# A hybrid state-space and attention step on one core: TensorE's and VectorE's order inside the state-space steps, and the order of the first matrix products

**Trace summary.** One profiled execution on the slowest core, in us unless ns is written; L12 is line 12 of the kernel. 1 busy time (PEld: TensorE's weight loads), 2 busy tenths in 40 slices (PEclk: granted clock), 3 DMA queues, 4 the chain that ended last, 5 costly groups with the idle time before them and its releaser, 6 DMA issues.

```text
span 1143.8 us, 20121 instructions
## 1 busy us (share of the span) xinstructions
PE 1128.5 (99%) x8136; PEld 1042.2 (91%) x8136; DVE 725.8 (63%) x1186; ACT 567.9 (50%) x1073; POOL 250.0 (22%) x211
## 2 busy tenths in 40 slices
PE   9999999999999999999999999999999999999997
PEld 8999999999779999998889988899889889989986
DVE  6465899997784644554763453574859438626845
ACT  6563676654797533344654242454327415614642
POOL 1056788871110000000000000000044015013203
PEclk9999999999999999999999999999999999999999
DMA  9443345456103543353556103215332323242152
GB/s 216 133 126 93 99 104 164 140 146 179 49 1 96 175 131 93 116 179 107 179 157 216 57 19 123 61 51 171 97 89 74 111 74 83 85 129 63 56 177 83
DMA packets 154140, 128.75 MB, mean 113 GB/s; under 512 B 15712, under 2 KB 127264, under 8 KB 153728
## 3 DMA queue, kind: packets, MB, share of 16 engines
q1 hardware_dynamic: 142560, 114.76, 34.1%
q10 hardware_dynamic: 11488, 12.70, 3.3%
HBM read 110.73 MB, written 16.84 MB: 112 GB/s over the span
## 4 chain that ended last, share of the span: by engine, by line
PE 90%; DVE 6%; ACT 3%; issue 1%; DMA 1%; DVEq 0%; SPq 0%; ACTq 0%
PE gp L2371 29%; PE gp L2771 14%; PE sp L2771 13%; PE gp L3084 6%; PE sp L3084 6%; PE gp L2848 4%; PE gp L2675 3%; PE gp L3037 2%; PE sp L3003 1%; ACT sc L1229 1%; PE sp L2675 1%; PE gp L2397 1%; PE sp L2875 1%; PE sp L2513 1%; PE sp L2501 1%
## 5 line engine op out<-in xcount | busy, mean ns | idle before, releaser
L1637 DVE TENSOR_TENSOR wL<-wraw,wH 128x1024 fp32r<-128x1024 f32 x140 | 180.3, 1290 | 156.1 <-ACT wH L954 153.7
L954 ACT ACTIVATE wH<-wraw 128x1024 fp32r<-128x1024 f32 x140 | 147.6, 1055 | 222.5 <-PE sp L2771 45.6
L2371 PE MATMUL gp<-aH,wH 128*128 128x288 f32 (+2 forms) x800 | 174.5, 300 | 0.0
L2371 PE MATMUL gp<-aH,wL 128*128 128x288 f32 (+2 forms) x800 | 171.9, 297 | 0.0
L2371 PE MATMUL gp<-aL,wH 128*128 128x288 f32 (+2 forms) x800 | 171.9, 297 | 0.0
L901 POOL TENSOR_TENSOR comb<-wraw 128x512 f32<-128x512 f32 x12 | 16.3, 1355 | 648.7 <-DMA wraw<-in_w_ff 582.1
L2371 PEld LDWEIGHTS gp<-aH,wH 128*128 128x128 f32 x800 | 130.0, 190 | 2.1 <-issue 1.6
L2371 PEld LDWEIGHTS gp<-aH,wL 128*128 128x128 f32 x800 | 130.4, 190 | 0.0
L2371 PEld LDWEIGHTS gp<-aL,wH 128*128 128x128 f32 x800 | 130.4, 190 | 0.0
L2771 PE MATMUL gp<-wH,fH 128*128 128x512 f32 x208 | 81.2, 390 | 0.0
L2771 PE MATMUL gp<-wL,fH 128*128 128x512 f32 x208 | 80.9, 389 | 0.0
(11 more groups left out here) (530 smaller groups left out, 2823.5 us busy)
## 6 DMA issues: line engine op xcount, KB each, us to landing
wraw<-in_w_ff SPq DMA_DIRECT2D x64, 512.0 KB, 4.2
wraw<-in_w_in SPq DMA_DIRECT2D x36, 512.0 KB, 4.5
gates_scratch<-sq ACTq DMA_DIRECT2D x16, 288.0 KB, 2.6
gate<-gates_scratch SPq DMA_DIRECT2D x16, 288.0 KB, 4.1
wraw<-in_p_att SPq DMA_DIRECT2D x8, 512.0 KB, 4.2
wraw<-in_w_glu SPq DMA_DIRECT2D x8, 512.0 KB, 3.9
wraw<-in_p_ssm SPq DMA_DIRECT2D x8, 512.0 KB, 3.8
wraw<-in_w_out SPq DMA_DIRECT2D x8, 512.0 KB, 4.0
```

Of the source, the lines that this page charges most:

```text
L954: s_.activation(wH[s][:], wraw[w][:], ACT.Copy).then_inc(wh_done, 1)
L1637: v.tensor_tensor(wL[s][:], wraw[w][:], wH[s][:], ALU.subtract).then_inc(wl_done, 1)
L2371: last = mm(gp[:, b + h, 0:n], w[:, k, :], y[:, k, c0:c0 + n], start=(k == 0 and w is wH[s] and y is xh), stop=(k == KT - 1 and w is wL[s]))
```

**Timings so far.**

- median of 3 runs: 1145.43 us
- profiled execution: 1145.58 us, its span 1143.8 us
- TensorE busy: 1128.5 us (99%)
- VectorE / ScalarE / GpSimd busy: 725.8 / 567.9 / 250.0 us
- chain that ended last: 90% TensorE, 6% VectorE, 3% ScalarE
- granted TensorE clock, mean: 0.997

**Task.**

```
h = rmsnorm(x) ; z = h @ w_in          # 1024 x 4608: u | q | k | v | gate_s | gate_a
u -> 64 groups of 16 channels, 64 complex states each:
    s[t] = abar * s[t-1] + bbar @ u[t]          (complex, diagonal)
    y[t] = re(s[t]) @ c_re - im(s[t]) @ c_im
y = gelu(y + d * u) ; y = y * sigmoid(y @ w_glu)
mixed = sigmoid(g_s) * (y @ p_ssm) + sigmoid(g_a) * (att @ p_att) ; x = x + rmsnorm(mixed @ w_out)
```

**Patch.** Four things change.

1. TensorE, first products: `first_slabs` becomes `first_half` and `second_half`. For the first 256 tokens all matmuls of one kind (wH·aH, wL·aH, wH·aL) stand together for both slabs, each kind behind its own wait, in place of one wait for everything of slab 1. `keep_busy(4)` and `keep_busy(3)` become 1 and 2. ScalarE and VectorE do their pieces in another order: `row_root(4)` and `row_scale(4)` earlier, the splits of slab 0 in front of the second piece.
2. TensorE, step m: `local_kernel(m + 1)` stands in front of `outputs(m)`.
3. VectorE, step m: `split_l(t0)` goes from between the scans and the turning back to behind `h_ready`.
4. SyncE's queue: `inputs_by_time(m + 1)` is issued one slab load earlier; `outputs_by_channel(m - 1)` stays.

```diff
+                if t >= 19 and (t - 16) % 3 == 0:
+                    m = (t - 16) // 3
                     sp.wait_ge(y_ps, m)
                     inputs_by_time(m + 1)
-                    outputs_by_channel(m - 1)
+                if t >= 20 and (t - 17) % 3 == 0:
+                    outputs_by_channel((t - 17) // 3 - 1)
@@ ScalarE, first pieces (VectorE's row_l, split_l, row_scale likewise)
             row_h(0)
+            split_h(0, 0)
             row_h(1)
-            split_h(0, 0)
             row_root(3)
+            row_root(4)
+            split_h(1, 1)
             row_h(2)
-            split_h(1, 1)
-            row_root(4)
             row_h(3)
@@ VectorE, scan_and_turn and ssm_step
-                t0 = SSM_SLABS[m][0] + AHEAD
-                split_l(t0, t0)
                 if m:
                     dve.wait_ge(y_ps, m)
...
                 scan_and_turn(m)
+                split_l(t0, t0)
                 split_l(t0 + 1, t0 + 1)
@@ TensorE
+            def first_half(t, done, w, y):
+                pe.wait_ge(*done)
+                for k in range(KT):
+                    mm(gp[:, t, 0:256], w[:, k, :], y[:, k, 0:256], start=(k == 0 and w is wH[t] and y is aH),
+                       stop=(k == KT - 1 and y is aL))
+            def second_half(t):
+                groups = ((wH[t], aH), (wL[t], aH), (wH[t], aL))
+                products = [(k, w, y) for w, y in groups for k in range(KT)] if t == 0 else \
+                           [(k, w, y) for k in range(KT) for w, y in groups]
+                for n, (k, w, y) in enumerate(products):
+                    if t == 0 and n == 2 * KT:
+                        pe.wait_ge(in_l, IN_X0 + KT)
+                    last = mm(gp[:, 2 + t, 0:320], w[:, k, :], y[:, k, 256:TT], start=(n == 0), stop=(n == 3 * KT - 1))
+                last.then_inc(gemm_done, 1)
...
-            keep_busy(4)
+            keep_busy(1)
             pe.wait_ge(xh_done, 2)
-            first_slabs(0)
-            pe.wait_ge(in_l, IN_X0 + KT)
-            first_slabs(1)
+            first_half(0, (wh_done, 1), wH[0], aH)
+            first_half(0, (wl_done, 1), wL[0], aH)
+            first_half(0, (xl_done, 2), wH[0], aL)
+            keep_busy(2)
+            turn_rows(3)
+            first_half(1, (wh_done, 2), wH[1], aH)
+            turn_rows(4)
+            first_half(1, (wl_done, 2), wL[1], aH)
+            first_half(1, (xl_done, 2), wH[1], aL)
+            pe.wait_ge(xl_done, 3)
+            pe.wait_ge(in_h, KT)
+            second_half(0)
+            turn_vectors()
+            second_half(1)
...
                 z_slab(c, c)
+                local_kernel(m + 1)
                 outputs(m)
-                local_kernel(m + 1)
                 inputs(m + 1)
```

More of the change, by code:

```diff
@@ L633, in _ @@
                     inputs_by_time(1)
-                if t >= 20 and (t - 17) % 3 == 0:
-                    m = (t - 17) // 3
+                if t >= 19 and (t - 16) % 3 == 0:
+                    m = (t - 16) // 3
                     sp.wait_ge(y_ps, m)
                     inputs_by_time(m + 1)
-                    outputs_by_channel(m - 1)
+                if t >= 20 and (t - 17) % 3 == 0:
+                    outputs_by_channel((t - 17) // 3 - 1)
             for t0, name in ((T_PATT, "p_att"), (T_GLU, "w_glu"), (T_PSSM, "p_ssm"), (T_WOUT, "w_out"), (T_XK, "w_xk"),
@@ L1687, in _ @@
             row_l(0)
+            split_l(0, 0)
             row_l(1)
-            split_l(0, 0)
             row_scale(3)
+            row_scale(4)
+            split_l(1, 1)
             row_l(2)
-            split_l(1, 1)
-            row_scale(4)
             row_l(3)
@@ L2374, in gemm @@
                 last.then_inc(gemm_done, 1)
[L2377 to L2408, removed]
@@ L2410, in turn_rows, with turn_vectors @@
+            def turn_vectors():
+                pe.wait_ge(vecs_loaded, 128)
+                tr(sp_[:, 2, 0:64], vecs[:], ident[0:64, 0:64]).then_inc(g_ps, 1)
+                pe.wait_ge(st5_loaded, 80)
+                pe.wait_ge(dt_ready, 1)
+                for i in range(5):
+                    last = tr(sp_[:, 3, i * PAIRS:(i + 1) * PAIRS], st5[:, i, :], ident[0:PAIRS, 0:PAIRS])
+                last.then_inc(st_ps, 1)
             def turn_rows(i):
```

**After the run.** Slower: a run takes 0.68% more time than it did.

| | before | after |
|---|---|---|
| median, same chip | 1145.93 us (6 runs, 1144.01 to 1147.25) | 1153.71 us (6 runs, 1152.54 to 1155.5) |
| profiled execution, span | 1145.58, 1143.8 us | 1155.5, 1153.7 us |
| TensorE's matmuls waiting for the states | 0.2 us, once | none |
| TensorE's matmuls waiting for the turned table | none | 8.0 us, in four |

The ratio is 1.0068, 95% interval [1.0058, 1.0079]: slower, by 7.8 us. The forecast was 1150.3 us, with 1142.5 to 1157 as the range. The profiled execution of after is the longest of its six, 1.8 us over the median, so its trace shows some 10 us where the medians differ by 7.8.

What follows compares the result with a forecast made beforehand. TensorE's own work was taken as the bound, with VectorE's loop nearly as long. First products -1.4 and the states' loop +6.2 gave +4.8 us on the profiled execution, 1150.3 us against a median of 1145.43; range 1142.5 to 1157.

Steps and rivals of the forecast that it cites:

- likeliest case: Whole kernel: the late slab load lengthens VectorE's loop; 1147 to 1154 us around 1150.3, chance 0.52.
- The load of slab t0 + 2 becomes late: SyncE's queue: this load must wait for the moved split of t0, which frees its buffer; VectorE idles about 4 us.
- VectorE's loop of 24.8 us: State-space steps: one round of VectorE takes 24.8 us, where TensorE needs 23.15.
- The relief: VectorE's steps: GpSimd uses its idle time, so turning and scans run nearly free, 4.5 + 2.6 us; turning back stays 8.1.
- Rival A: VectorE's steps: GpSimd fills the wait, the loop stays at or under 23.15 us; 1143.0 us, chance 0.22.
- rival B: VectorE's steps: no relief from GpSimd, loop 27.1 us; 1159.5 us, chance 0.18 with all between it and the forecast.
- From the states to the turned table, 16.4 us: Step 5 to 6: late rounding, evacuation and ScalarE's tables let TensorE turn the table 16.4 us after step 5's states.
- H(5): The time when VectorE gives the states of step 5, forecast at 243.4 us.
- The first products, -1.4 us: Start of TensorE's work: the second half begins at 21.8 in place of 23.19 us, a gain of 1.4 us.
- The local kernel in front: TensorE's steps: waits for states of up to 0.4 us disappear, at most 1.2 us in all.
- The queue edit as a cover of some 5 us a step: SyncE's queue: earlier loads of u save nothing themselves but keep away a second wait; without it 3 to 5 us a step.
- +6.2 for the states' loop: Steps up to step 6: its inputs end at 272.2 us instead of 266.0, a loss of 6.2 us.

Runs made afterwards that it cites:

- e1: Changed kernel with VectorE's split of slab t0 put back between the scans and the turning back: 1146.35 us, ratio to before 1.0005.
- e2: Changed kernel with three wraw buffers for slabs 14 to 34, the split still behind the states: 1145.21 us, ratio to before 0.9996.
- e4: Changed kernel with the 8 loads of z issued one slab load later on SyncE's queue: 1151.42 us, ratio to before 1.0050.
- e5: Kernel before with the new order of the first products alone: 1146.09 us, ratio to before 0.9996.
- e9: Kernel before with local_kernel(m + 1) in front of outputs(m) alone: 1146.14 us, ratio to before 0.9993.
- e6: Kernel before with VectorE's split of slab t0 moved behind the states alone, queue unchanged: 1160.24 us, ratio to before 1.0119.
- e10: Kernel before with the loads of the scan inputs u issued one slab load earlier alone: 1146.26 us, ratio to before 0.9999.
- e8: e7 with the 32 small transposes spread over the first half of slab 3's products: 1149.56 us, ratio to before 1.0032.
- e7: e2 with the 8 loads of the turned table issued by SyncE instead of ScalarE: 1149.66 us, ratio to before 1.0027.

**Why the prediction was right, and where its size was off.**

The direction, the cause and the place were right, and the time lay in the likeliest case's own range; it came out 3.4 us above the middle. Two things of the kernel before were misread or left out: the earlier trace rows, and the clock behind a stall. Point by point:

- **The load of slab t0 + 2 becomes late.** Shown from both sides: e1 takes the order away, e2 the buffer, and either ends the loss. What the changed profile was to show is there: VectorE idle before the third split in steps 2 to 5 by 4.7, 5.3, 4.1 and 5.8 us (about 4 was forecast), released by the rounding, released by the load; steps of 24.5, 24.7, 25.8 and 24.2 us (24 to 25.5 was forecast); TensorE idle before the turned table, by 0.3, 2.2, 2.3 and 3.3 us (1 to 2 was forecast).
- **VectorE's loop of 24.8 us.** The states of step 1 are given at 144.12 + 0.72 = 144.84 and those of step 5 at 243.88 + 0.17 = 244.05. That is 24.80 us a step. The relief was where the forecast had it: the turning reads are free, the scans take 1.36 and 1.33, five of the six operations of the turning back meet GpSimd. The terms are right as well as the sum: from the states to the next turning it is 8.4 us on average over these four steps (8.2 forecast), with landings of 4.1, 4.7, 5.3 and 4.1 us, mean 4.6, as in the earlier trace rows; from there to the states 16.4 (16.5 forecast). Rival A needed this loop at 23.15, rival B at 27.1. That the mean came out to the hundredth is luck, since single steps lie 1.6 us apart.
- **From the states to the turned table, 16.4 us: too short in the step that counts.** Behind H(5) it is 261.85 - 244.05 = 17.8. 1.2 of the 1.4 more is the landing, 5.8 us there against the 4.6 of the earlier trace rows. It is the longest landing of the trace, and the forecast had only the one row. Whether the 8 loads of z behind it in the queue made it longer is open (e4).
- **The clock: left out.** TensorE's 66 matmuls behind the stall of 3.31 us took 10.31 us against 8.78 in the earlier trace rows, because the clock was granted at 0.5 (1.2 GHz) for 3.4 us after it. The stall of 2.25 us that ends at 211.02 did the same, the one of 2.16 us that ends at 185.74 did not. Two spells made some 3 us in the profiled execution. The prediction counted the stall and not what the clock takes behind it.
- **The first products, -1.4 us: right at their place, wrong in the sum.** The second half began at 21.78 (forecast 21.8). The steps begin only 0.4 us earlier in the profiled execution, since the clock was low for 6.8 us between 40 and 50 us here and for 3.4 us in the trace before; in e5, with 3.4 us as well, they begin 1.6 us earlier, and at step 7 nothing is left. The prediction asked what would be late next and looked at slab 2's weights. It should have looked at its own finding: a loop of VectorE as long as TensorE's. A head start of one engine in front of such loops can be a loan.
- **The local kernel in front, and the earlier trace rows.** The prediction allowed at most 1.2 us and took it as inside the sum. The bound was misread: the matmuls waited only 0.2 us, the other 1.0 us is waits of weight loads. Rival A's time of 1143.0 us, which gives back 1.0 of the 1.2, has the same fault. e9 shows no gain, within an interval that would allow one.
- **The queue edit as a cover of some 5 us a step.** Right in kind (e6, 14.2 us instead of 7.8). Without it the wait for u came in three steps, not in all.

The sum for the profiled execution, at step 7's inputs (274.8 against 264.7, +10.1): waits for the turned table +8.0, clock behind two of them about +3.0, waits for the states -0.2, start of the steps -0.4. These make 10.4, 0.3 us too much. The forecast there was +4.8: +6.2 for the states' loop and -1.4 for the first products. Of the 5.3 us more, 3.0 are the clock, 1.0 the head start, 1.4 the longer way to the table. In the medians the miss is 3.4 us, as the profiled execution was a long one.

Open is why e5 loses its head start and e10, which begins step 0 at the same time (101.7) with the same order on VectorE, keeps it (263.4). The two traces run alike to 0.1 us until 144.4. Then GpSimd begins its next operation 1.6 us earlier in e5, and VectorE's copy of 8 elements meets it; in e10 it does not. VectorE and GpSimd in e5, then in e10:

```profile
144.40 1.40 DVE L1832 COPY hs<-init 128x8 f32<-128x8 f32 x1
...
144.35 1.42 POOL L798 TENSOR_TENSOR raw<-raw,turns 128x576 f32<-128x576 f32 x1
```

```profile
144.52 0.17 DVE L1833 COPY hs<-init 128x8 f32<-128x8 f32 x1
...
145.97 1.42 POOL L799 TENSOR_TENSOR raw<-raw,turns 128x576 f32<-128x576 f32 x1 [1.58 <-ACT raw L1042]
```

GpSimd is released by ScalarE, which is 2.3 us ahead in e5 there. ScalarE gets ahead at its loads of the turned table, which wait for the store of the 32 KB table: the store is issued at 130.75 in e5 and at 130.86 in e10 and lands 1.6 and 3.9 us later. Why it lands so differently is open, and each kernel has one trace here.

No version with the full result beats the kernel before by more than the measurement can tell: e2 is 0.7 us under it with an interval that holds 1. e2 is the one to take if the split is to stand behind the states.

**What to carry to other kernels.**

An operation that frees a buffer is two operations: ask not only who needs its result but which load waits for its end, and what stands behind that load's user on each in-order engine. Moving it later delays the next load by the same time, and with two buffers that load comes back into the loop; a third buffer makes the move harmless. When several engines' loops are of one length, an edit that speeds up one of them, or gives it a head start, can be worth nothing until the others are shortened too (e5; e10's trace kept one), while one that lengthens any of them lengthens the kernel.

**What the runs showed of the hardware that was not expected.**

- A load of one slab (512 KB), issued on SyncE's queue when its buffer came free, was usable 3.8 to 5.8 us later (steps 1 to 5 of the changed kernel and of e4). The estimate of 3.2 us from the Trainium skill (DMA: Bandwidth & Descriptors, Anatomy of one DMA), made for DMAs from another queue, was short in each of these steps.
- Behind stalls of TensorE of 2.25 and 3.31 us the granted clock fell to 0.5 for 3.4 us; behind one of 2.16 us it did not (all in the changed kernel). In e9 it fell to 0.5 behind one of 2.08 us, in e1 it stayed at 1.00 behind one of 1.90. The length of the stall alone does not decide it.
- Between 40 and 50 us the clock was at 0.5 for no time, 3.4 us or 6.8 us, and kernels with one order on TensorE up to there differ: 3.4 us before and none in e10; 3.4 us in e5 and e2, 6.8 in e1 and in the changed kernel. By the difference of 1.5 us at step 0's inputs between before and e10, 3.4 us of low clock cost about 1.5 us (an estimate); a single trace would have been read wrongly (e8).
- VectorE's copy of 128x8 elements took 0.17 us alone and up to 1.40 us where it met a GpSimd operation.
- Taking 3.3 us of DMA issues a step from ScalarE made the kernel some 4 us slower (e7). VectorE's operations take longer in its trace, as where they meet GpSimd's; that this, and not the wait of 2.1 us for the table's DMA on its new queue, is the price is argued and not shown.
